# Identity products of TensorE into unread PSUM columns, at about forty places of a transformer kernel

### Which function is being tuned?

```python
# first block, layer l
x = x + g_m * o                                   # o: the mixer's output
hf = rms_norm(x, norm_ffn[l]) * (1.0 + sc_f) + sh_f
x = x + g_f * swiglu(hf, ffn_w_in[l], ffn_w_out[l])
...
# second block, layer i
xn = rmsnorm(h, attn_norm_g)
proj = jnp.einsum('bld,dc->blc', xn, w_in)
...
h = h + jnp.einsum('blc,cd->bld', mix, w_out)
hn = rmsnorm(h, ffn_norm_g)
ff = jax.nn.silu(jnp.einsum('bld,df->blf', hn, w_gate)) * jnp.einsum('bld,df->blf', hn, w_up)
return h + jnp.einsum('blf,fd->bld', ff, w_down)
```

### Which lines change?

A new function `hold` issues a number of products of the 128x128 identity with itself into the last quarter of a PSUM bank. The call sites pass the number ("beats") and the bank. In neighbourhood attention `turn` also exchanges the order of its two waits.

```diff
+        def hold(pe, beats, bank):
+            for _ in range(beats):
+                pe.matmul(ps[:, bank, 3 * P:4 * P], ident, ident, start=True, stop=True)
...
                     pe_products_fresh(pe, halves, fresh)
+                    if halves[-1][0] + halves[-1][1] - halves[0][0] < T:
+                        hold(pe, 8, 7)
...
+            hold(pe, 2, 4)
             pe.wait_ge(s["squares_ready"], n.at("squares_ready") + KD)
...
             mm.then_inc(s["norm_sums"], 1)
+            hold(pe, 3, 4)
             pe.wait_ge(s["norm_scale"], n.at("norm_scale") + 1)
...
             mm.then_inc(s["norm_rows"], 1)
+            hold(pe, 13 if len(chunks) > 5 else 9, 7)
...
+            item_beats = {13: 4, 25: 13}
+            event_beats = {6: 3, 10: 6, 14: 9, 18: 9, 32: 3, 46: 15}
+            turn_beats = {36: 15, 42: 15, 48: 15, 52: 13, 54: 10}
             def item(at):
+                hold(pe, item_beats.get(at, 0), 2)
...
                     for k in range(KD):
+                        hold(pe, 3 if k else 16, 3)
                         pe.wait_ge(s["parts_ready"], fresh + k + 1)
                         products(0, k)
...
-            def event(kind, i):
+            def event(kind, i, beats=0):
                 ev = front_no[kind, i]
                 if ev:
                     pe.wait_ge(s["front_post_read"], ev)
+                hold(pe, beats, 7)
...
+                    if at in turn_beats:
+                        pe.wait_ge(s["front_read"], at)
+                        hold(pe, turn_beats[at], (at + 1) % 2)
                     if u:
                         turn(u - 1)
...
             event("sub", 7)
+            hold(pe, 28, 3)
...
             def decay(st):
+                if not st:
+                    hold(pe, 17, 5)
...
             def turn_first(st):
+                if not st:
+                    hold(pe, 11, 6)
...
             def level(st, l):
+                if not st and l == 1:
+                    hold(pe, 7, 6)
...
+            def hold_free(e):
+                pe.wait_ge(s["post_y"], e)
+                hold(pe, 4, 6 - 2 * (e % 2))
...
             spread(1)
+            hold_free(1)
             products(4)
...
             products(7)
+            hold(pe, 9, 4)
...
-            def turn(u):
-                pe.wait_ge(s["near_p"], u + 1)
+            def turn(u, beats=0):
                 if u >= 1:
                     pe.wait_ge(s["near_copied"], u)
+                hold(pe, beats, 4)
+                pe.wait_ge(s["near_p"], u + 1)
...
-                step(u)
+                step(u, {28: 5, 29: 7}.get(u, 0))
...
-                    event(*first)
+                    event(*first, 6 if at == 36 else 0)
                 if 24 <= at < 29:
+                    hold(pe, {27: 3, 28: 4}.get(at, 0), 6)
                     chunk_raw(at - 24)
```

More of the change, by code:

```diff
@@ L1151, in pe_front @@
                 if front_event(at):
-                    event(*front_event(at))
+                    event(*front_event(at), event_beats.get(at, 0))
                 if at >= 31:
                     u = at - 31
+                    if at in turn_beats:
+                        pe.wait_ge(s["front_read"], at)
+                        hold(pe, turn_beats[at], (at + 1) % 2)
                     if u:
@@ L1654, in pe_post @@
             spread(1)
+            hold_free(1)
             products(4)
             spread(2)
+            hold_free(2)
             products(5)
             spread(3)
+            hold_free(3)
             products(6)
             products(7)
+            hold(pe, 9, 4)
         def act_post(act, n):
@@ L1974, in weigh, with step @@
                 mm.then_inc(s["near_out"], 1)
-            def step(u):
+            def step(u, beats=0):
                 if u:
-                    turn(u - 1)
+                    turn(u - 1, beats)
                 if u < UNITS:
```

### Where does the old version spend its time?

How to read it: one execution, slowest core, us unless ns; L and a number is a source line. 1 busy time by engine, 2 the same in 40 slices (tenths; PEclk the granted TensorE clock), 3 DMA queues, 4 the chain that set the end, 5 groups by cost and what they waited for, 6 DMA issues and landing times.

```text
span 3748.1 us, 60177 instructions
## 1 busy us (share of the span) xinstructions
PE 3503.5 (93%) x24152; PEld 3031.3 (81%) x24152; DVE 1510.3 (40%) x2656; ACT 1269.5 (34%) x1808; POOL 1171.1 (31%) x812
## 2 busy tenths in 40 slices
PE   6998878888999999999999999998999999989998
PEld 4677667877788788888778888978999988777887
DVE  4976754434121222565532124454312244542121
ACT  3545432223111111355544223254432232544222
POOL 1221112213222233121145453223444532234453
PEclk9999889989999999899999999999999999999999
DMA  4310000001432311111123232111222211122222
GB/s 193 130 68 29 31 1 2 2 13 63 174 125 84 142 64 65 35 40 46 41 79 105 88 104 66 57 46 63 78 96 84 95 67 58 46 68 87 98 95 90
DMA packets 65310, 273.56 MB, mean 73 GB/s; under 512 B 9841, under 2 KB 10993, under 8 KB 62065
## 3 DMA queue, kind: packets, MB, share of 16 engines
q1 hardware_dynamic: 61120, 268.04, 20.8%
q10 hardware_dynamic: 4016, 3.03, 0.3%
HBM read 268.95 MB, written 2.10 MB: 72 GB/s over the span
## 4 chain that ended last, share of the span: by engine, by line
issue 52%; PE 20%; POOL 19%; DVE 6%; ACT 1%; DMA 1%; POOLq 0%; SPq 0%; ACTq 0%; DVEq 0%
POOL w_lo L370 18%; PE ps L382 9%; PE ps L1052 3%; DVE arena L1343 2%; DVE arena L1329 1%; DMA raw<-in_even_in 1%; PE ps L1548 1%; PE ps L1137 1%; PE ps L1554 0%; PE ps L1115 0%; DVE arena L1350 0%; PE ps L1457 0%; PE ps L1125 0%; PE ps L1128 0%; POOLq L365 0%
## 5 line engine op out<-in xcount | busy, mean ns | idle before, releaser
L370 POOL TENSOR_TENSOR w_lo<-raw,w_hi 128x512 fp32r<-128x512 f32 (+1 forms) x760 | 1098.6, 1467 | 2296.0 <-ACT w_hi L315 2296.0
L315 ACT CAST w_hi<-raw 128x1024 fp32r<-128x1024 f32 (+1 forms) x380 | 419.7, 1104 | 1486.7 <-PE ps L382 1176.1
L382 PE MATMUL ps<-act_hi,w_hi 128*128 128x512 f32 (+2 forms) x2304 | 655.8, 339 | 19.1 <-POOL w_lo L370 13.6
L382 PE MATMUL ps<-act_lo,w_hi 128*128 128x512 f32 (+2 forms) x2304 | 651.7, 337 | 0.0
L382 PE MATMUL ps<-act_hi,w_lo 128*128 128x512 f32 (+2 forms) x2304 | 651.4, 337 | 0.0
L382 PEld LDWEIGHTS ps<-act_hi,w_hi 128*128 128x128 f32 x2304 | 406.6, 189 | 82.6 <-issue 22.6
L382 PEld LDWEIGHTS ps<-act_hi,w_lo 128*128 128x128 f32 x2304 | 408.7, 189 | 48.0
L382 PEld LDWEIGHTS ps<-act_lo,w_hi 128*128 128x128 f32 x2304 | 408.9, 189 | 45.9
L514 DVE TENSOR_TENSOR nscr<-nscr,ps 128x512 f32<-128x512 f32 (+2 forms) x132 | 69.7, 556 | 851.4 <-PE ps L382 829.0
L382 PE MATMUL ps<-ff_hi,w_hi 128*128 128x512 f32 (+2 forms) x1056 | 297.0, 335 | 0.0
L382 PE MATMUL ps<-ff_hi,w_lo 128*128 128x512 f32 (+2 forms) x1056 | 297.0, 335 | 0.0
(11 more groups left out here) (420 smaller groups left out, 5587.6 us busy)
## 6 DMA issues: line engine op xcount, KB each, us to landing
raw<-in_gu SPq DMA_DIRECT2D x176, 512.0 KB, 3.3
arena<-in_ada SPq DMA_DIRECT2D x24, 2048.0 KB, 8.1
raw<-in_dn SPq DMA_DIRECT2D x64, 704.0 KB, 4.0
raw<-in_in SPq DMA_DIRECT2D x56, 512.0 KB, 3.3
raw<-in_even_in SPq DMA_DIRECT2D x28, 512.0 KB, 3.4
raw<-in_odd_in SPq DMA_DIRECT2D x24, 512.0 KB, 3.3
raw<-in_out SPq DMA_DIRECT2D x16, 512.0 KB, 3.3
raw<-in_even_out SPq DMA_DIRECT2D x8, 512.0 KB, 3.3
```

The source lines that it names most:

```text
L315: act.copy(w_hi[:, j, 0:cols], raw[:, j, 0:cols]).then_inc(s["hi_ready"], 1)
L370: ins = pool.tensor_tensor(w_lo[:, j, c], raw[:, j, c], w_hi[:, j, c].bitcast(F32), ALU.subtract)
L382: mm = pe.matmul(ps[:, 2 * j + b, 0:cn], wt[:, j, w], acts[:, k, c0:c0 + cn], start=(k == 0 and wt is w_hi and acts is hi), stop=(k == kt ...
```

### How long did it take before?

| | before |
|---|---|
| median of 3 runs | 3742.7 us (3740.07 to 3755.59) |
| the profiled execution | 3749.85 us, span 3748.1 us |
| TensorE busy with products | 3503.5 us, 93% |
| TensorE weight loads | 3031.3 us, 81% |
| VectorE, ScalarE, GpSimd busy | 1510.3, 1269.5, 1171.1 us |
| mean granted TensorE clock | 0.97 |
| mean DMA rate | 73 GB/s |

### Faster or slower?

About level: a run takes 0.41% less time than it did.

The changed kernel takes 3729.71 us (median of 7 runs, 3726.61 to 3735.19) where the kernel before takes 3742.7 us (3740.07 to 3755.59): 13.0 us less. The ratio, 0.9959 with a 95% interval of 0.9947 to 0.9972, is an estimate of its own and not the quotient of these two medians; of 3742.7 us it is 15.3 us, with 10.5 to 19.8 us as interval. So the gain is 13 to 15 us. The prediction was 31 us less. The profiled executions lie further apart, 3749.85 and 3729.54 us, because that of the kernel before is 7 us above its own median.

What follows compares the result with a forecast made beforehand. TensorE, busy 93% of the span, was taken to bound the kernel. Gains of 18, 17, 4, 5 and 11 us sum to 55 us, of which 31 us were kept, giving 3712 us, range 3688 to 3737 us.

Steps and rivals of the forecast that it cites:

- a bit over half of the sum: Share of the 55 us expected to reach the end: 31 us, as TensorE waits for VectorE and some dips get nothing.
- the entry to the delta rule: Products at low clock behind waits of 6.99 and 4.45 us there; identity products were to gain 5 us.
- the idle waits let the clock fall: TensorE's clock drops behind waits, mean 0.97, about 112 us of full-speed work not given; ready products then take twice their time.
- the beats themselves are mostly free: Identity products ahead of a part or scale from another engine cost nothing as long as they end first.
- The price: About 425 identity products at 182 to some 420 ns each, roughly 80 us at the short duration, against 245 us idle.
- The sum of gains by place: Gains at norms, first layer's projection, start, delta rule's entry and the rest, together 55 us.
- the seven norms: 18 or 14 identity products in each norm fill 3 to 6 us of waiting; 2 to 3 us gained each, 18 us.
- the ten waits of the first layer's projection: About ten filled waits in the first layer's projection, 1.5 to 2 us gained at each, 17 us.
- the start: Identity products at the kernel's start were to gain 4 us.
- the rest: All places outside the norms, first layer's projection, start and delta rule's entry, together 11 us of gain.
- The reason given for the loss: Behind a norm products often wait for VectorE's parts again, so faster TensorE waits longer; some dips stand where nothing is added.
- the way to the other side: Identity products outlast their waits: 180 us at low clock, 50 us in the way, 3770 us; 5% slower by over 0.5%.

### Why was the prediction right in direction and wrong in size?

The main cause of the measured outcome is TensorE's clock: with identity products in the waits the mean granted clock rose from 0.971 to 0.989, the full-speed work not given (time multiplied by 1 - clock) fell from 108.6 to 41 us, and the real products became shorter: 2.32 us to 1.29 us for the five products of a norm, 0.65 us to 0.40 us for the pairs behind its wait. The kernel went from 3742.7 to 3729.71 us, 13 us less by the medians and 15.3 us by the ratio. Of the 67.6 us of clock only a fifth arrived, and that is where the prediction of 31 us missed: it summed 55 us of gain by place and kept a bit over half of the sum, and at the norms and the places from the entry to the delta rule on far less was kept.

- **That the idle waits let the clock fall and that products in them keep it up** was right. Where identity products (the beats) fill a wait of 4 us at 388 us the windows behind it show a clock of 1.00 instead of 0.60 and 0.84; where nothing was put in, at 3290 us, it is 0.50 after 4 us idle, where it was 0.57 before.
- **That the beats themselves are mostly free** was right. They take 109.9 us, and the gaps that hold them grew by only 12.4 us in all. The price was set too low: 80 us was reckoned with the 182 ns of the shortest record, but each product is two records, and 16 of them take 3.82 us, 0.24 us each.
- **The sum of gains by place, 55 us before anything is taken off, was too large.** In the two profiled executions the real products became 45 us shorter: 15.0 us at the seven norms where 18 were reckoned, 10.0 us at the ten waits of the first layer's projection for 17, 4.2 us at the start for 4, 6.0 us at the entry to the delta rule for 5, and 9.7 us in the rest for 11. The mis-sized term here is the first layer's projection. The start came out as reckoned by luck: kernels without any beats there were 2.9 and 1.6 us shorter there as well.
- **That a bit over half of the sum is kept is the step that failed most.** Spread evenly over the places, 31 of 55 us mean that the norms keep 10 us, the start and the first layer's projection 12 us, the rest 9 us. With the beats of the norms alone the kernel was 3 us faster (ratio 0.9992, interval 0.9982 to 1.0002). With those of the start and the first layer's projection alone it was 10 us faster (0.9973, 0.9962 to 0.9984), near its 12. With only the others, from the entry to the delta rule on, it was 2.6 us faster (0.9993, 0.9983 to 1.0003). The norms' 15.0 us of shorter products were cut by 6.9 us of longer waits; the entry to the delta rule lost 1.3 us instead of gaining, and the second block's projections 5.8 us, 2.9 us of it at the beats, against 6.6 us won at the output projection behind the delta rule.
- **The reason given for the loss**, that a faster TensorE only waits longer for VectorE, was right and half of it. Between the two profiled executions 20 of the 45 us were kept. 12.4 us went back into gaps without beats, nearly all of them waits for VectorE's parts or reads of PSUM, which TensorE now reaches sooner. The other 12.4 us went back at the beats, of which 5.7 us at one place and 3 us at two, and some 4 us of them were again waits for VectorE or a barrier.
- **The beats as a cost**, the way to the other side, is real mainly at three of 61 places. 17 beats at the entry to the delta rule stand behind a barrier at which the clock has already fallen; they took 6.74 us, and the next products began 4.65 us after what they needed was there. Taking them away won 2.9 us in the trace, as those products then ran at the low clock themselves. Six beats in each layer of the second block stand behind the wait that they should fill, with no gap after them; taking them away made TensorE 1.4 us earlier there in three kernels. With the six away alone the kernel took 3729.5 us, with the 17 away too 3724.94 us (ratio 0.9955, interval 0.9939 to 0.9971), so that in the total neither stands out of the spread.
- **One execution was taken for the kernel.** The profiled execution of before took 3749.85 us, 7 us above the median, and the clock's loss of 112 us was read from it. Executions of one kernel differ by the low clock that they happen to get: over the 42 runs of the kernel before, 3734.5 to 3753.5 us, time follows the work not given with a correlation of 0.91, 0.70 us for each us. So the 20 us between the two profiled executions are only 13 us between the medians.

That makes two exchange rates. Low clock that comes by chance costs 0.70 us per us. Low clock that the beats take away was worth 13.0 / 67.6 = 0.2. The two traces show where the rest of it went: the granted clock gave back about 112.4 - 41.0 = 71 us, of which 45.1 us fell on real products and the rest on time without any, and the gaps took 24.8 of these 45.1 us back. Why chance low clock costs more is not shown by a run; that more of it falls on stretches where TensorE doesn't wait would explain it. The prediction used 31 / 112 = 0.28 of all of it, though the beats gave back only 67.6 us.

What stays open: how much is real of the 8.1 us by which the seven norms became shorter in the traces. Their own kernel's 3 us says less, and stages without any beats moved by as much by chance: with only the first layer's beats the second norm, which then has none, was 6.2 us longer than before. So gains of one stage read from one pair of traces are good to a few us only.

On the low clock that varies without a cause in the program, the Trainium skill, page "TensorE: Matmul & The Clock Gate", section "What's actually happening", says that the number of slow products at a kernel's start differs from run to run of the same kernel. The runs here don't count those, but show that the clock differs from run to run over a whole kernel: its mean over the span was between 0.968 and 0.974 in the 42 runs of the kernel before.

### What carries over to other kernels?

Filling waits with products that nobody reads kept TensorE at 2.4 GHz here and is free where a gap remains behind the filling. Before adding them, ask of each wait what ends it: where what the wait is for comes sooner when TensorE is sooner (the output projection here, 6.6 us, with waits of 1.98 us in both traces) the clock reaches the end, where another engine feeds the next products part by part (the norms, 3 us in a kernel of their own) most of it does not. Put none behind a barrier or behind the wait itself, check each place for a gap after the filling, and judge small changes of this kind by many runs with their granted clock beside them, not by two traces.

### What was not expected of the hardware?

- The clock also falls in stretches in which TensorE was hardly idle: 0.73 over 6 us with 6.00 us busy at 2448 us, behind 6 us with 5.55 us busy. Such dips were there in one execution and absent in the next of nearly the same code.
- The same program spreads by 19 us (3734.5 to 3753.5 us) on one core, most of it along with the granted clock (correlation 0.91).
- A float32 product of 128x128 with 128 columns stands as two pairs of weight load and product, and takes 0.24 us at the full clock (32 records in 3.82 us) and 0.40 us at a clock that was mostly low (34 records in 6.74 us).
